# Another map of the on-chip memory in a float32 transformer kernel: buffers at other offsets within 2048 bytes

**Profiler page.** The page is one execution under the profiler, slowest core; times in us unless marked ns, Lnnn a source line. Parts: engine busy times, 40 slices in busy tenths (PEclk is TensorE's granted clock), DMA queues, the critical chain, the costliest instruction groups (busy, mean ns, idle before and its releaser), DMA issues.

```text
span 2868.1 us, 30436 instructions
## 1 busy us (share of the span) xinstructions
PE 2759.3 (96%) x12614; PEld 2195.6 (77%) x12614; DVE 1531.4 (53%) x2035; ACT 1061.6 (37%) x1488; POOL 387.3 (14%) x196
## 2 busy tenths in 40 slices
PE   5689999899999999899999999999999999999998
PEld 4568888677777777678888777788888777788886
DVE  7888867645545445564345555544344455443343
ACT  3333233443433334343234455432223455422231
POOL 3444544400000000000000001010010011010010
PEclk8799999999999999999999999999999999999999
DMA  7354645221112111122222221222222212222222
GB/s 274 129 211 178 255 165 210 104 82 66 68 60 74 59 64 69 45 88 95 89 103 96 96 74 59 84 93 100 92 90 100 97 72 74 74 103 96 89 99 70
DMA packets 45689, 297.18 MB, mean 104 GB/s; under 512 B 4976, under 2 KB 5104, under 8 KB 16368
## 3 DMA queue, kind: packets, MB, share of 16 engines
q1 hardware_dynamic: 45408, 294.71, 28.4%
q10 hardware_dynamic: 144, 0.52, 0.1%
HBM read 293.12 MB, written 2.10 MB: 103 GB/s over the span
## 4 chain that ended last, share of the span: by engine, by line
PE 89%; DVE 3%; ACT 1%; issue 1%; POOL 0%; DVEq 0%; ACTq 0%; POOLq 0%
PE PS L408 87%; PE PS L453 2%; DVE H2Lb L1204 0%; ACT H1H L791 0%; DVE XT L1207 0%; DVE WL L1204 0%; DVE AA L1204 0%; DVE AR L1226 0%; DVE H1L L1204 0%; DVE STAT L1453 0%; DVE SB L1207 0%; ACT WH L791 0%; DVE T1b L1204 0%; DVE T1c L1204 0%; DVE T0c L1204 0%
## 5 line engine op out<-in xcount | busy, mean ns | idle before, releaser
L408 PE MATMUL PS<-H1H,WH 128*128 128x512 f32 x2240 | 899.0, 401 | 34.4 <-DVE H1L L1204 28.6
L408 PE MATMUL PS<-H1H,WL 128*128 128x512 f32 x2240 | 880.1, 393 | 0.0
L408 PE MATMUL PS<-H1L,WH 128*128 128x512 f32 x2240 | 879.6, 393 | 0.0
L1204 DVE TENSOR_TENSOR WL<-RAW,WH 128x1024 fp32r<-128x1024 f32 (+1 forms) x330 | 435.3, 1321 | 379.5 <-ACT WH L791 378.7
L791 ACT ACTIVATE WH<-RAW 128x1024 fp32r<-128x1024 f32 (+2 forms) x409 | 450.0, 1102 | 268.8 <-PE PS L408 257.5
L408 PEld LDWEIGHTS PS<-H1H,WH 128*128 128x128 f32 x2240 | 425.2, 190 | 139.4 <-issue 40.5
L408 PEld LDWEIGHTS PS<-H1L,WH 128*128 128x128 f32 x2240 | 425.4, 190 | 91.1 <-issue 5.3
L408 PEld LDWEIGHTS PS<-H1H,WL 128*128 128x128 f32 x2240 | 424.9, 190 | 90.6
L1656 POOL TENSOR_TENSOR WL<-RAW,WH 128x1024 fp32r<-128x1024 f32 (+2 forms) x79 | 229.6, 2912 | 235.7 <-ACT WH L791 235.1
L1226 DVE CUSTOM_DVE_ANT_0 AR<-AR,COND,CO 128x1024 f32<-128x1024 f32 x112 | 237.4, 2161 | 0.4
L408 PE MATMUL PS<-H2Hb,WH 128*128 128x512 f32 x384 | 160.1, 417 | 11.0 <-DVE H2Lb L1204 11.0
(11 more groups left out here) (246 smaller groups left out, 3331.4 us busy)
## 6 DMA issues: line engine op xcount, KB each, us to landing
RAW<-stream SPq DMA_DIRECT2D x170, 1024.0 KB, 4.8
AR<-stream SPq DMA_DIRECT2D x56, 1024.0 KB, 6.9
RAW<-stream SPq DMA_DIRECT2D x64, 704.0 KB, 4.0
RT<-ret SPq DMA_DIRECT2D x2, 1536.0 KB, 6.2
RAW<-stream SPq DMA_DIRECT2D x4, 640.0 KB, 7.0
XT<-xt SPq DMA_DIRECT2D x2, 1024.0 KB, 9.0
y<-XT SPq DMA_DIRECT2D x8, 256.0 KB, 2.5
ATT<-att SPq DMA_DIRECT2D x1, 576.0 KB, 3.4
```

The costliest lines, as they stand in the source:

```text
L408: return nc.tensor.matmul(out, weights, moving, start=start, stop=stop, skip_group_check=True)
L1204: return nc.vector.tensor_tensor(out, a, b, op)
```

**Old kernel.**

| what | before |
|---|---|
| time, median of 3 runs | 2869.44 us (2867.78 to 2869.6) |
| the profiled execution, its own time | 2869.84 us |
| its span in the trace | 2868.1 us |
| TensorE busy, matmuls | 2759.3 us, 96% |
| TensorE busy, weight loads | 2195.6 us, 77% |
| VectorE busy | 1531.4 us, 53% |
| ScalarE busy | 1061.6 us, 37% |
| GpSimd busy | 387.3 us, 14% |
| granted TensorE clock, mean | 0.98 |

**Computes.**

```python
x = x + g1 * mixer(norm(x))                            # first block, layer 0 pool, layer 1 attention
x = x + g2 * (silu(conv(h @ w_up_a)) * (h @ w_up_v)) @ w_down
...
proj = h @ w_in[l]                                     # second block, two layers
x = x + concatenate([ret, sb]) @ w_out[l]
x = x + (silu(h @ w_gate[l]) * (h @ w_up[l])) @ w_down[l]
```

**Modification.** Every buffer from `H1H` on is allocated at another byte offset; `MOD`, `AB` and `KON` move into the room between `XT` and `H1H`. Sizes, types, instructions and their order stay. Offsets within 2048 bytes of the buffers that feed TensorE's split products:

| buffer | before | after |
|---|---|---|
| H1H, H1L | 1152, 1152 | 0, 256 |
| H2Hb, H2Lb | 1088, 1088 | 0, 512 |
| H2Hc, H2Lc | 1088, 1088 | 768, 1024 |
| GHa, GLa | 1088, 1088 | 1024, 1536 |
| GHb, GLb | 1088, 1088 | 256, 384 |
| GHd, GLd | 1088, 1088 | 32, 0 |
| H2Ha, H2La | 1088, 1088 | 1888, 1888 |
| WH0, WH1, WH2 | 1152, 640, 128 | 512, 0, 1536 |
| WL0, WL1, WL2 | 1664, 1152, 640 | 1024, 512, 0 |

The core of the diff:

```diff
...
-        self.H1H, self.H1L = at("H1H", 17536, 4096, F32R), at("H1L", 33920, 4096, F32R)
-        self.RAW = [at(f"RAW{i}", 50304 + 8192 * i, SLOT) for i in range(2)]
-        self.WH = [at(f"WH{i}", 66688 + 5632 * i, WSLOT, F32R) for i in range(3)]
-        self.WL = [at(f"WL{i}", 83584 + 5632 * i, WSLOT, F32R) for i in range(3)]
...
-        self.CO = at("CO", 104576, NCOL)
-        self.MOD, self.AB, self.KON = at("MOD", 106176, 112), at("AB", 106624, 40), at("KON", 106784, 2)
-        self.BAS, self.ONE128 = at("BAS", 106816, 576), at("ONES", 109120, 128)
+        self.MOD, self.AB, self.KON = at("MOD", 17536, 112), at("AB", 17984, 40), at("KON", 18144, 2)
+        self.H1H, self.H1L = at("H1H", 18432, 4096, F32R), at("H1L", 35072, 4096, F32R)
+        self.RAW = [at(f"RAW{i}", 51456 + 8192 * i, SLOT) for i in range(2)]
+        self.WH = [at(f"WH{i}", 68096 + 5632 * i, WSLOT, F32R) for i in range(3)]
+        self.WL = [at(f"WL{i}", 84992 + 5632 * i, WSLOT, F32R) for i in range(3)]
...
+        self.CO = at("CO", 105984, NCOL)
+        self.BAS, self.ONE128 = at("BAS", 107584, 576), at("ONES", 109888, 128)
...
-        self.AR = [at("AR0", 109632, SLOT), at("AR1", 117824, SLOT), at("AR2", 126016, SLOT)]
...
-        early = {"SQ": [at(f"SQ{i}a", 138304 + 2048 * i, 512) for i in range(2)], "R": at("Ra", 142400, 512),
...
-        self.PH, self.PL = at("H2Ha", 158784, 4096, F32R), at("H2La", 175168, 4096, F32R)
...
-        self.AH, self.AL = at("H2Hb", 109632, 4096, F32R), at("H2Lb", 126016, 4096, F32R)
...
-        self.SB = [at("SB0", 202368, 1536), at("SB1", 208512, 1536)]
...
+        self.AR = [at(f"AR{i}", 110400 + 8192 * i, SLOT) for i in range(3)]
...
+        early = {"SQ": [at(f"SQ{i}a", 139072 + 2048 * i, 512) for i in range(2)], "R": at("Ra", 143168, 512),
...
+        self.PH, self.PL = at("H2Ha", 159584, 4096, F32R), at("H2La", 175968, 4096, F32R)
...
+        self.AH, self.AL = at("H2Hb", 110592, 4096, F32R), at("H2Lb", 127488, 4096, F32R)
...
+        self.SB = [at("SB0", 203840, 1536), at("SB1", 209984, 1536)]
...
-        self.GH = [at("GHa", 158784, 5632, F32R), at("GHb", 130112, 5632, F32R)]
-        self.GL = [at("GLa", 181312, 5632, F32R), at("GLb", 152640, 5632, F32R)]
...
-        gh, gl = at("GHd", 113728, 5632, F32R), at("GLd", 136256, 5632, F32R)
...
+        self.GH = [at("GHa", 160768, 5632, F32R), at("GHb", 131328, 5632, F32R)]
+        self.GL = [at("GLa", 183808, 5632, F32R), at("GLb", 153984, 5632, F32R)]
...
+        gh, gl = at("GHd", 114720, 5632, F32R), at("GLd", 139264, 5632, F32R)
...
-        self.HH, self.HL = at("H2Hc", 113728, 4096, F32R), at("H2Lc", 130112, 4096, F32R)
-        self.RT = at("RT", 146496, 3072)
...
+        self.HH, self.HL = at("H2Hc", 115456, 4096, F32R), at("H2Lc", 132096, 4096, F32R)
+        self.RT = at("RT", 148480, 3072)
...
```

More of the change, by code:

```diff
@@ L236, in __init__ @@
         self.XT = at("XT", 1152, 4096)
-        self.H1H, self.H1L = at("H1H", 17536, 4096, F32R), at("H1L", 33920, 4096, F32R)
-        self.RAW = [at(f"RAW{i}", 50304 + 8192 * i, SLOT) for i in range(2)]
-        self.WH = [at(f"WH{i}", 66688 + 5632 * i, WSLOT, F32R) for i in range(3)]
-        self.WL = [at(f"WL{i}", 83584 + 5632 * i, WSLOT, F32R) for i in range(3)]
-        self.SS, self.SG = at("SS", 100480, 512), at("SG", 102528, 512)
-        self.CO = at("CO", 104576, NCOL)
-        self.MOD, self.AB, self.KON = at("MOD", 106176, 112), at("AB", 106624, 40), at("KON", 106784, 2)
@@ L244, in __init__ @@
-        self.BAS, self.ONE128 = at("BAS", 106816, 576), at("ONES", 109120, 128)
-        self.PS = [nc.alloc_psum_tensor(f"PS{i}", [128, 512], F32) for i in range(8)]
-        self.AR = [at("AR0", 109632, SLOT), at("AR1", 117824, SLOT), at("AR2", 126016, SLOT)]
-        self.COND = at("COND", 134208, 1024)
-        early = {"SQ": [at(f"SQ{i}a", 138304 + 2048 * i, 512) for i in range(2)], "R": at("Ra", 142400, 512),
-                 "T": [at(f"T{i}a", 144448 + 2048 * i, 512) for i in range(3)],
-                 "V": [at(f"V{i}a", 150592 + 2048 * i, 512) for i in range(4)]}
@@ L252, in __init__ @@
-        self.PH, self.PL = at("H2Ha", 158784, 4096, F32R), at("H2La", 175168, 4096, F32R)
-        self.PU = [at(f"U{i}", 191552 + 2112 * i, 528) for i in range(2)]
-        self.PV = [[at(f"V{j}{i}", 195776 + 4224 * i + 2112 * j, 528) for j in range(2)] for i in range(2)]
-        self.AH, self.AL = at("H2Hb", 109632, 4096, F32R), at("H2Lb", 126016, 4096, F32R)
-        self.ATT = at("ATT", 142400, 1152)
-        self.QT = [at(f"QT{i}", 147008 + 6144 * i, 1536) for i in range(2)]
-        self.KT = [at(f"KT{i}", 159296 + 6144 * i, 1536) for i in range(2)]
@@ L271, in __init__ @@
-        self.NORM = [early] * 3 + [late] * 6
-        self.GH = [at("GHa", 158784, 5632, F32R), at("GHb", 130112, 5632, F32R)]
-        self.GL = [at("GLa", 181312, 5632, F32R), at("GLb", 152640, 5632, F32R)]
[L275 to L278, removed]
@@ L279, in __init__ @@
-        gh, gl = at("GHd", 113728, 5632, F32R), at("GLd", 136256, 5632, F32R)
-        si = [at(f"SId{i}", 162880 + 2048 * i, 512) for i in range(2)]
+        self.MOD, self.AB, self.KON = at("MOD", 17536, 112), at("AB", 17984, 40), at("KON", 18144, 2)
+        self.H1H, self.H1L = at("H1H", 18432, 4096, F32R), at("H1L", 35072, 4096, F32R)
+        self.RAW = [at(f"RAW{i}", 51456 + 8192 * i, SLOT) for i in range(2)]
+        self.WH = [at(f"WH{i}", 68096 + 5632 * i, WSLOT, F32R) for i in range(3)]
@@ new lines, in __init__ @@
+        self.WL = [at(f"WL{i}", 84992 + 5632 * i, WSLOT, F32R) for i in range(3)]
+        self.SS, self.SG = at("SS", 101888, 512), at("SG", 103936, 512)
+        self.CO = at("CO", 105984, NCOL)
+        self.BAS, self.ONE128 = at("BAS", 107584, 576), at("ONES", 109888, 128)
+        self.PS = [nc.alloc_psum_tensor(f"PS{i}", [128, 512], F32) for i in range(8)]
+        self.AR = [at(f"AR{i}", 110400 + 8192 * i, SLOT) for i in range(3)]
+        self.COND = at("COND", 134976, 1024)
+        early = {"SQ": [at(f"SQ{i}a", 139072 + 2048 * i, 512) for i in range(2)], "R": at("Ra", 143168, 512),
+                 "T": [at(f"T{i}a", 145216 + 2048 * i, 512) for i in range(3)],
+                 "V": [at(f"V{i}a", 151360 + 2048 * i, 512) for i in range(4)]}
@@ new lines, in __init__ @@
+        self.PH, self.PL = at("H2Ha", 159584, 4096, F32R), at("H2La", 175968, 4096, F32R)
+        self.PU = [at(f"U{i}", 192384 + 2112 * i, 528) for i in range(2)]
+        self.PV = [[at(f"V{j}{i}", 196608 + 4224 * i + 2112 * j, 528) for j in range(2)] for i in range(2)]
+        self.AH, self.AL = at("H2Hb", 110592, 4096, F32R), at("H2Lb", 127488, 4096, F32R)
+        self.ATT = at("ATT", 143872, 1152)
+        self.QT = [at(f"QT{i}", 148480 + 6144 * i, 1536) for i in range(2)]
+        self.KT = [at(f"KT{i}", 160768 + 6144 * i, 1536) for i in range(2)]
@@ new lines, in __init__ @@
+        self.VV = [at(f"VV{i}", 173056 + 6144 * i, 1536) for i in range(2)]
+        self.OT, self.VF, self.STAT = at("OT", 185344, 4096), at("VF", 201728, 512), at("STAT", 203776, 16)
+        self.AT = [at(f"T{i}b", 209984 + 2048 * i, 512) for i in range(3)]
+        self.AV = [at(f"V{i}b", 216128 + 2048 * i, 512) for i in range(4)]
+        self.SB = [at("SB0", 203840, 1536), at("SB1", 209984, 1536)]
+        self.PT = [at("PT0", 216128, 1536), at("PT1", 222272, 1536)]
+        late = {"SQ": [at(f"SQ{i}q", 110592 + 2048 * i, 512) for i in range(2)], "R": at("Rc", 114688, 512),
+                "T": [at(f"T{i}c", 116736 + 2048 * i, 512) for i in range(3)],
+                "V": [at(f"V{i}c", 122880 + 2048 * i, 512) for i in range(4)]}
@@ new lines, in __init__ @@
+        self.NORM = [early] * 3 + [late] * 6
+        self.GH = [at("GHa", 160768, 5632, F32R), at("GHb", 131328, 5632, F32R)]
+        self.GL = [at("GLa", 183808, 5632, F32R), at("GLb", 153984, 5632, F32R)]
+        self.Y = [[at(f"Ya{i}", 206336 + 2048 * i, 512) for i in range(2)],
+                  [at(f"Yb{i}", 176512 + 2048 * i, 512) for i in range(2)]]
+        self.SI = [[at(f"SIa{i}", 210432 + 2048 * i, 512) for i in range(2)],
+                   [at(f"SIb{i}", 180608 + 2048 * i, 512) for i in range(2)]]
@@ L281, in __init__ @@
+        gh, gl = at("GHd", 114720, 5632, F32R), at("GLd", 139264, 5632, F32R)
+        si = [at(f"SId{i}", 161792 + 2048 * i, 512) for i in range(2)]
         self.GH += [gh, gh]
@@ L283, in __init__ @@
         self.SI += [si, si]
-        self.HH, self.HL = at("H2Hc", 113728, 4096, F32R), at("H2Lc", 130112, 4096, F32R)
-        self.RT = at("RT", 146496, 3072)
[L287 to L297, removed]
+        self.HH, self.HL = at("H2Hc", 115456, 4096, F32R), at("H2Lc", 132096, 4096, F32R)
+        self.RT = at("RT", 148480, 3072)
+        self.Q = [at(f"Q{i}", 160768 + 2048 * i, 512) for i in range(3)]
+        self.K = [at(f"K{i}", 166912 + 2048 * i, 512) for i in range(3)]
+        self.G = [at(f"G{i}", 173056 + 2048 * i, 512) for i in range(2)]
```

(8 more changed lines are left out.)

**Outcome.** The edit hardly moved the run time (-0.38%).

The kernel takes 2859.26 us after the change (median of five runs, 2854.93 to 2859.93), against 2868.93 us before (five runs). The ratio is 0.9962, 95% interval 0.995 to 0.9973: faster by 0.4%. The profiled execution took 2855.32 us with a span of 2853.5 us, 14.6 us under the span before, so the trace shows the upper end of the gain, whose median is 9.7 us.

What follows compares the result with a forecast made beforehand. TensorE, with 89% of the chain that ended last, was taken to set the end. Gains of 90, 23, 8, 25 and 1 us less 2 us lost summed to 145 us, 2724 us; likeliest 2750 us, range 2715 to 2862 us.

Steps and rivals of the forecast that it cites:

- The step that failed: TensorE's split products: a moving operand at a multiple of 256 bytes would cost 512 cycles, 213.3 ns from start to start.
- Each good move: FFN and H2 products on TensorE: moving operands from offset 1088 to a multiple of 256 bytes would save 20 ns each.
- The attention stage with H2Hb and H2Lb: Products on H2Hb and H2Lb, 3 x 384, would give back 20 ns each, 23 us.
- The rival: Moving rows' place against weight rows slows products; H1 would reach 233.3 ns, kernel 2914 us; chance of slower 0.15.
- the likeliest case: Whole kernel: 2750 us, between the full sum at 2724 us and half of these gains at 2797 us.
- the H1 term: Products on H1H and H1L, 3 x 2240, would give back 13.3 ns each, 90 us.

**Why the prediction was wrong: the size of the gain, and the grid.**

**The main cause.** The kernel went from 2868.9 to 2859.3 us because 2592 of the 3648 products on the FFN buffers and H2 became cheaper; the 6720 products on H1 and the 1056 on GHd and GLd did not. Whether a product runs at the best pace seen, 226.7 ns from start to start, depends on the distance between its moving rows and the weight rows, taken within 256 bytes, not on where either lies. Before, H1 and the weights were a multiple of 512 bytes apart and ran at 226.7 ns; the FFN products and H2 were 64 bytes off and cost 233.3 ns. The change made most of these distances multiples of 256. That the new places of H1, `RAW` and the weights are not needed for the gain is shown by moving only the buffers from byte 109632 up by 64 bytes on the old map: the FFN products fell to 226.7 ns and the kernel took 2851.5 us against 2868.8. Work buffers of the other engines moved along there, but with GHd 32 bytes and GLb 128 bytes lower on the new map, and nothing else moved, GHd with GLd and GHb with GLb came to 226.7 ns too. That it is the distance is shown by three more runs on the new map: all weights moved alone by 128 bytes brought H1 to 232.3 ns and the kernel to 2897.9 us; H1 moved by 128 bytes, with the `RAW` slots and without the weights, brought it to 232.3 ns and 2893.9 us; H1 and the weights moved together by 64 bytes left H1 at 226.7 ns.

**What held.** TensorE sets the end, and the interval between two starts is the price: in the profiled executions the matmul time fell by 14.3 us and the span by 14.6. That the places of the buffers make the difference between 226.7 and 233.3 ns was read rightly from the old trace. VectorE and ScalarE followed without a new wait: TensorE's idle time before the products of H1H with WH was 34.4 us before and 34.0 after.

**The step that failed.** The prediction read 226.7 and 233.3 ns as 32 and 48 cycles more than 512, took these for the 4-byte columns left from the end of the moving rows to the next multiple of 256 bytes, and concluded that H1 at such a multiple would fall from 226.7 to 213.3 ns. That term was 90 of its 145 us and measured nothing: H1 runs at 226.7 ns at 0 and 256 as it did at 1152, and no place of the 512-column products in any of the kernels went lower. Two points had been laid on a line, though they differ in two ways, in their own offset and in their distance to the weights.

**Terms that were mis-sized by the same step.** Each good move was to give 20 ns and gave at most 6.7. GHa and GLa: 528 x 6.7 = 3.5 us, where 10.6 was forecast; the trace shows 3.4. GHb and GLb: 528 x 4.4 = 2.3 us, where about 8 was forecast. The attention stage with H2Hb and H2Lb, from the first to the last of their starts: 3.5 us (3.5 ahead at 559 us, 7.0 at 1144 us), where 23 was forecast. H2Hc and H2Lc: 2.0 us by the starts in the two traces, where 8 was forecast. GHd and GLd: forecast a gain of about 5 us together, measured none, 233.3 ns before and after, since GHd at 32 is off the weights, which lie at multiples of 512. Moving GHd down by 32 bytes and GLb by 128 brought both stages to 226.7 ns and the kernel to 2851.5 us.

**The rival.** The prediction named the place of moving rows against weight rows as the way to a slower kernel, 2914 us. The mechanism is the one that acts. Its conclusion was wrong: a mix of distances 0 and 256 costs H1 nothing.

**The range.** The time, 2859.3 us, lies inside 2715 to 2862 us, near the upper end, by the width of the range and not by the mechanism behind it; the likeliest case, 2750 us, was 109 us too low, of which the H1 term is 90. The sum without it and with 6.7 ns for 20 would have been about 2851 us (2768 products x 6.7 ns = 18.5 us off 2869.4), still 8 us too low, as GHd with GLd gave nothing and GHb with GLb and H2 less than 6.7 ns.

**What to carry to other kernels.**

Where TensorE streams without a wait, measure the interval between starts for each moving buffer; two values at one shape and one granted clock are a sign that places matter. Then put moving buffers and weight buffers a multiple of 256 bytes apart: here that is worth up to 3% of each 512-column fp32r product that was off, and one constant, 64 bytes on every buffer from byte 109632 up, did it. Before a price is extrapolated below the best that the trace shows, look for another way in which the two points differ, and count the buffer that fits best now as already at its floor.

**What the runs showed of the hardware.**

The weight load of the next product starts with the present one. The timeline of TensorE's matmuls in the kernel after, start and duration in us:

```profile
1404.13 0.39 PE L408 MATMUL PS<-H1L,WH 128*128 128x512 f32 x1
1404.36 0.39 PE L408 MATMUL PS<-H1H,WL 128*128 128x512 f32 x1
```

The timeline of its weight loads in the same stretch:

```profile
1404.14 0.19 PEld L408 LDWEIGHTS PS<-H1H,WL 128*128 128x128 f32 x1
1404.37 0.19 PEld L408 LDWEIGHTS PS<-H1H,WH 128*128 128x128 f32 x1
```

The load for H1H with WL starts at 1404.14, with the matmul before it. It runs for 0.19 of the 0.227 us. By these records both operands are being read at the same time, and a clash of the two reads may be the reason for the dependence on their distance; that is argued, and no run isolates it. The Trainium skill, in TensorE: Matmul & The Clock Gate, section "Step-by-step: what each phase is for", says that the next weights load while a matmul runs, that the moving operand and the weights are read through two independent ports, and that matmuls of 512 columns follow each other every 216 ns or so. The overlap agrees with this trace. As far as speed goes the independence does not agree with these runs: moving only the weights by 128 bytes cost each H1 product 5.6 ns, and the measurement decides. Nor was 216 ns seen for these fp32r products; the best stretch is at 226.7.

With 512 columns, a distance that is a multiple of 256 bytes gave 226.7 ns in every long stretch without a wait that was looked at. One that is not gave no fixed price: GHb with GLb ran at 228.9 ns in one kernel and 233.4 in another, with GHb, GLb and the weights at the same places in both and only H1 and RAW moved. Even one kernel has two prices. With the weights alone 128 bytes lower, GHd with GLd ran at 233.3 ns in one layer (9.10 us / 39) and at 231.0 in the next (9.01 / 39), on the same buffers and at a granted clock of 1.00 both times:

```profile
2050.43 0.40 PE L408 MATMUL PS<-GHd,WH 128*128 128x512 f32 x1
...
2059.53 0.40 PE L408 MATMUL PS<-GHd,WH 128*128 128x512 f32 x1
...
2675.36 0.39 PE L408 MATMUL PS<-GHd,WH 128*128 128x512 f32 x1
...
2684.37 0.39 PE L408 MATMUL PS<-GHd,WH 128*128 128x512 f32 x1
```

Means between 228.9 and 233.4 ns occurred. A table of price by distance therefore can't be made from these runs; what else sets the price stays open.

The difference by place was seen with 512 columns only. With the products cut to 448 columns, GHd with GLd, 32 and 0 bytes off the weights, ran at 202.5 ns and H1, which fits, at 202.7.
